# A two-layer trunk on eight cores: the order of groups and layers, and one layer's weights on the chip at a time

**Trace summary.** One profiled execution on the slowest core, in us unless ns is written; L12 is line 12 of the kernel. 1 busy time (PEld: TensorE's weight loads), 2 busy tenths in 40 slices (PEclk: granted clock), 3 DMA queues, 4 the chain that ended last, 5 costly groups with the idle time before them and its releaser, 6 DMA issues.

```text
span 445.3 us, 7273 instructions; the slowest of 8 cores (441.5 to 445.3 us)
## 1 busy us (share of the span) xinstructions
PE 420.8 (94%) x2228; PEld 195.4 (44%) x2271; DVE 296.5 (67%) x637; ACT 176.5 (40%) x296; POOL 155.0 (35%) x250
## 2 busy tenths in 40 slices
PE   2888999999999999999999999999999999999993
PEld 1433445444444444444444444444444444444442
DVE  2766646666985687966587666777657655776744
ACT  3434244375123733347233761046312560443244
POOL 8455001710026453651047282072003410463042
PEclk9899999999999999999999999999999999999997
DMA  7999999991607906730437005000050004430013
GB/s 199 172 174 168 215 242 217 177 163 32 99 6 138 182 17 134 201 138 2 69 104 282 22 8 93 8 29 4 1 96 0 0 2 46 97 141 26 3 49 142
DMA packets 36167, 43.43 MB, mean 98 GB/s; under 512 B 27616, under 2 KB 28160, under 8 KB 34560
## 3 DMA queue, kind: packets, MB, share of 16 engines
q0 software_dynamic: 4288, 20.45, 24.1%
q1 hardware_dynamic: 5344, 14.88, 10.9%
q10 hardware_dynamic: 26496, 7.62, 9.9%
HBM read 42.19 MB, written 10.09 MB: 117 GB/s over the span
## 4 chain that ended last, share of the span: by engine, by line
PE 76%; DMA 11%; POOL 4%; DVE 3%; issue 2%; ACT 2%; another core or an unknown queue 1%; ACTq 0%; DVEq 0%; POOLq 0%
PE pF L337 40%; PE pF L359 21%; DMA xg<-x 11%; PE pF L326 10%; PE pF L348 2%; PE pT L369 2%; PE pF L342 1%; POOL win L1158 1%; DVE Tt L886 1%; ACT vscr L590 1%; ACT hb L609 1%; PE pF L474 1%; DVE vn_sb L834 0%; POOL ssx L1174 0%
## 5 line engine op out<-in xcount | busy, mean ns | idle before, releaser
L337 PE MATMUL pF<-hT,win 128*128 128x512 bf16 x1000 | 228.8, 379 | 5.1 <-DMA win<-win_h 3.2
L337 PEld LDWEIGHTS pF<-hT,win 128*128 128x128 bf16 x1024 | 98.7, 98 | 119.5 <-issue 6.4
L359 PE MATMUL pF<-wout,mix 128*128 128x512 bf16 (+1 forms) x511 | 112.0, 376 | 1.2 <-DMA wout<-wout_h 0.6
L359 PEld LDWEIGHTS pF<-wout,mix 128*128 128x128 bf16 x520 | 50.5, 98 | 60.3 <-issue 1.9
L590 ACT ACTIVATE vscr<-xg 128x1024 bf16<-128x1024 f32 (+2 forms) x53 | 51.7, 975 | 52.6 <-DVE xg L918 35.0
L918 DVE TENSOR_TENSOR xg<-pF,xg 128x512 f32<-128x512 f32 (+1 forms) x65 | 43.2, 679 | 33.3 <-PE pF L359 33.1
L1172 POOL TENSOR_SCALAR ssx<-ssx 128x1 f32<-128x1 f32 (+3 forms) x24 | 13.8, 575 | 137.8 <-ACT vscr L590 137.3
L326 PE MATMUL pF<-win,hT 128*128 128x512 bf16 x248 | 56.3, 381 | 0.6 <-issue 0.3
L609 ACT ACTIVATE hb<-xg,ssx 128x1024 bf16<-128x1024 f32 x28 | 30.7, 1141 | 59.0 <-DMA hT<-hb 35.5
L631 ACT ACTIVATE vscr<-pF 128x512 f32<-128x512 f32 x32 | 19.1, 597 | 70.5 <-PE pF L326 55.1
L1172 POOL TENSOR_SCALAR ss<-ss 128x4 f32<-128x4 f32 (+1 forms) x34 | 9.5, 280 | 95.2 <-DVE ss L846 94.3
(11 more groups left out here) (105 smaller groups left out, 328.2 us busy)
## 6 DMA issues: line engine op xcount, KB each, us to landing
win<-win_h POOLq DMA_DIRECT2D x8, 1024.0 KB, 46.9
y<-xg SPq DMA_DIRECT2D x12, 512.0 KB, 3.4
xg<-x SPq DMA_DIRECT2D x9, 512.0 KB, 5.5
wout<-wout_h POOLq DMA_DIRECT2D x4, 1024.0 KB, 34.1
xg<-x POOLq DMA_DIRECT2D x7, 512.0 KB, 47.6
win<-win_h POOLq DMA_DIRECT2D x4, 256.0 KB, 13.3
win<-win_h POOLq DMA_DIRECT2D x2, 512.0 KB, 21.7
wout<-stp_h POOLq DMA_DIRECT2D x2, 480.0 KB, 57.1
```

The costliest lines, as they stand in the source:

```text
L337: r = h.matmul(out=pF[bank][:, :], lhsT=win[l][:, block, k, c * 128:(c + 1) * 128], rhs=hT[:, k, :], start=(k == 0), stop=(k == 7))
L359: r = h.matmul(out=pF[bank][:, 0:w], lhsT=mix[:, k, i * 128:(i + 1) * 128], rhs=wout[l][:, hf, k, c0:c0 + w], start=(k == 0), stop=(k == 7))
```

**Starting point.**

| what | value |
|---|---|
| median of runs | 446.68 us |
| profiled execution: its time / span of its slowest core | 446.9 / 445.3 us |
| spans of the eight cores | 441.5 to 445.3 us |
| TensorE matmul busy | 420.8 us (94%) |
| VectorE / ScalarE / GpSimd busy | 296.5 / 176.5 / 155.0 us |
| DMA moved | 43.43 MB, mean 98 GB/s |
| longest TensorE wait | 7.9 us at the head (on VectorE) |
| TensorE waits for input weights | 3.2 us, 2 times |

**Task.**

```python
def layer(x, past_pool, start_pos, norm_g, w_in, w_pool, pool_scale, v_norm_g, w_s, b_s, w_out):
    h = rmsnorm(x, norm_g)
    proj = jnp.einsum('btd,de->bte', h, w_in)      # a_in | a_gate | u | v | b_gate
    ...
    a_out = pool_mix(ctx, past_pool.shape[1], start_pos, w_pool, pool_scale) * jax.nn.silu(a_gate)
    vn = rmsnorm(v.reshape(B, T, N_HEADS_B, HEAD_DIM_B), v_norm_g.reshape(N_HEADS_B, HEAD_DIM_B))
    b_out = chunk_mix(u.reshape(B, T, N_HEADS_B, HEAD_DIM_B), vn, w_s, b_s).reshape(B, T, W_B)
    b_out = b_out * jax.nn.silu(b_gate)
    y = x + jnp.einsum('bte,ed->btd', jnp.concatenate([a_out, b_out], axis=-1), w_out)
    ...
for l in range(DEPTH):                             # DEPTH = 2, then a final rmsnorm
    yp, npp, nvp = layer(yp, empty_past, 0, *params)
    ys, nps, nvs = layer(ys, state_pool[l], PAST_LEN, *params)
```

**Change tried.** All four groups go through layer 0 and then all four through layer 1. `win` and `wout` are held once; layer 1's blocks are loaded over layer 0's in the fourth item and at the start of the fifth. `xg` holds all 16 tiles, so no slot is used twice, and the staging area lies in its last four. The sample rows go with items 2 and 5; tables of waits, and the order in which results are stored, follow.

```diff
@@ -33,7 +32,10 @@
 
 A_IN, A_GATE, U, V, B_GATE = range(5)
 
-ITEMS = [(2 * p + j, l) for p in range(NG // 2) for l in range(2) for j in range(2)]
+ITEMS = [(G, l) for l in range(2) for G in range(NG)]
+
+SAMPLE = {2: 0, 5: 1}
+PREPARE = {1: 0, 4: 1}
 LAST = len(ITEMS) - 1
 HF = (slice(0, 512), slice(512, 1024))
 
...
@@ -118,11 +120,11 @@
         def ps(name, shape, dt):
             return es.enter_context(nc.psum_tensor(name, list(shape), dt))
 
-        win = [sb(f"win{l}", [128, 5, 8, 512], BF16) for l in range(2)]
-        wout = [sb(f"wout{l}", [128, 2, 8, 512], BF16) for l in range(2)]
+        win = sb("win", [128, 5, 8, 512], BF16)
+        wout = sb("wout", [128, 2, 8, 512], BF16)
         wpool = sb("wpool", [128, 2, 4, 128], BF16)
         wsT = sb("wsT", [128, 2, 4, 128], BF16)
-        xg = sb("xg", [128, NSLOT, D], F32)
+        xg = sb("xg", [128, NT, D], F32)
         hb = sb("hb", [128, NHB, D], BF16)
         hT = sb("hT", [128, 8, GT], BF16)
         a_sb = sb("a_sb", [128, 2, AW], F32)
...
@@ -173,7 +175,7 @@
         ds_s = smpb[Q[3], 0:512]
 
 
-        stg = wout[1][:, :, :, :].rearrange("p a k e -> p (a k e)").bitcast(F32)
+        stg = xg[:, NT - TPG:NT, :].rearrange("p t d -> p (t d)")
         mask = stg[:, 0:128]
         identf = stg[:, 3200:3328]
         wsf = [stg[:, 128 + 512 * l:640 + 512 * l].rearrange("p (h i) -> p h i", h=4) for l in range(2)]
...
@@ -221,9 +213,16 @@
 
         def sync_program(h):
             sp = Once(h)
-            h.dma_start(out=xg[:, 0, :], in_=x_d[0:128, :]).then_inc(s["x_sp0"], 16)
+
+            def load_rows(G):
+                for t in range(TPG * G, TPG * G + TPG):
+                    h.dma_start(out=xg[:, t, :], in_=x_d[t * 128:t * 128 + 128, :]).then_inc(s[f"x{t}"], 16)
+
+            h.dma_start(out=xg[:, 0, :], in_=x_d[0:128, :]).then_inc(s["x0"], 16)
             h.dma_start(out=g_bc[:, 0:258], in_=bsr_d[:, :]).then_inc(s["ld_bias"], 16)
             sp.wait_ge(s["w_out0_1"], 16)
+            sp.wait_ge(s["x7"], 16)
+            load_rows(2)
             h.dma_start(out=xs_sb, in_=xs_d[:, :]).then_inc(s["ld_xs"], 16)
             h.dma_start(out=wb[:, :], in_=wb_d[0:1, :].broadcast_to([NS, 16])).then_inc(s["ld_wb"], 16)
             h.dma_start(out=vg_bc[:, 1, :], in_=vng_d[1]).then_inc(s["ld_vg1"], 16)
...
@@ -233,7 +232,10 @@
             sp.wait_ge(s["red_sum"], 8)
             for c in range(8):
                 h.dma_start(out=sv[:, :, 64 * c:64 * c + 64], in_=red[16 * c:16 * c + 16, :, :]).then_inc(s["ssum_moved"], 16)
-            sp.wait_ge(s["consts"], 14)
+
+            sp.wait_ge(s["consts"], 16)
+            sp.wait_ge(s["ssum_moved"], 128)
+            load_rows(3)
             h.dma_start(out=g_bc[:, :], in_=fng_d[0:1, :].broadcast_to([128, D])).then_inc(s["ld_fng"], 16)
             for l in range(2):
                 h.dma_start(out=pso_d[l][:, 0:PB - 1, :], in_=st_d[l][:, 1:PB, :]).then_inc(s["pso_out"], 16)
...
@@ -266,23 +264,18 @@
                 h.dma_start(out=pp_d[l], in_=halo[:, l, :, :].rearrange("p g t -> p (g t)")).then_inc(s["pp_out"], 16)
 
             sample_rows(0)
-            for G in range(2):
-                store(G, 0, 4 * G + 1)
-                store(G, 1, 4 * G + 2)
-                load(8 + 4 * G)
-                store(G, 2, 4 * G + 3)
-                load(9 + 4 * G)
-                store(G, 3, 4 * G + 4)
-                load(10 + 4 * G)
-                load(11 + 4 * G)
-                if G == 0:
-                    sp.wait_ge(s["smp_pool"], 10)
-                    h.dma_start(out=psc_bc, in_=psc_d[1:2, :].broadcast_to([NS, WA])).then_inc(s["ld_psc"], 16)
+            chunk_rows(0)
+            pool_rows(0)
+            sp.wait_ge(s["smp_pool"], 10)
+            sp.wait_ge(s["cvp_out"], 16)
+            h.dma_start(out=psc_bc, in_=psc_d[1:2, :].broadcast_to([NS, WA])).then_inc(s["ld_psc"], 16)
+            for i in range(TPG):
+                store(0, i, 1 + i)
             sample_rows(1)
-            chunk_rows(0)
+            for i in range(TPG):
+                store(1, i, 5 + i)
             sp.wait_ge(s["smp_dve"], 13)
             h.dma_start(out=ys_d[:, :], in_=xs_sb).then_inc(s["ys_out"], 16)
-            pool_rows(0)
             for i in range(TPG):
                 store(2, i, 9 + i)
             chunk_rows(1)
@@ -291,8 +284,7 @@
                 sp.wait_ge(s["tail_y_dve"], i + 1)
                 r0 = SEQ - GT + 128 * i
                 h.dma_start(out=y_d[r0:r0 + 128, HF[1]], in_=ytail[i][:, HF[1]]).then_inc(s["y_tail0_sp" if i == 0 else "y_tail"], 16)
-            for t in range(NSLOT):
-                sp.wait_ge(s[f"y_out{t}"], 32 if t < TPG else 16)
+            sp.wait_ge(s["y_out"], 192)
             sp.wait_ge(s["pso_out"], 64)
             sp.wait_ge(s["cvs_out"], 32)
             sp.wait_ge(s["cvp_out"], 32)
...
@@ -597,9 +589,9 @@
 
                 G, l = ITEMS[n + 1]
                 if l == 0:
-                    act.wait_ge(*x_landed(G, i))
+                    act.wait_ge(s[f"x{G * TPG + i}"], 16)
                 else:
-                    act.wait_ge(s["x_add"], 8 * n)
+                    act.wait_ge(s["x_add"], 8 * (n - NG + 2))
                 act.wait_ge(s["next_sq"], 4 * n + i)
                 square(x_rows(G, i), 4 * (n + 1) + i).then_inc(s["next_sq"], 1)
 
...
@@ -1309,36 +1305,46 @@
             pool.wait_ge(s["consts"], 7)
             for n, (G, l) in enumerate(ITEMS):
                 v_stage(n)
-                if n == 5:
+                if n == 6:
                     sample_root(2, 58, 21)
                     pool.wait_ge(s["smp_pool"], 22)
-                if n == 2:
-
-                    pool.wait_ge(s["consts"], 16)
-                    pool.wait_ge(s["ssum_moved"], 128)
+                if n == NG - 1:
+
+                    load_wpool(1)
+                    pool.wait_ge(s["v_mm"], 4 * n + 4)
+                    load_win(1, V, 0, 8, "w_v1")
+                if n == NG:
+                    pool.wait_ge(s["out_mm"], 8 * n)
                     load_wout(1, 0)
                     load_wout(1, 1)
                 a_stage(n)
+                if n == NG - 1:
+                    pool.wait_ge(s["a_mm"], 4 * n + 4)
+                    load_win(1, A_IN, 0, 8, "w_a1")
                 if n == 0:
-                    for block, name in ((V, "v"), (A_IN, "a"), (A_GATE, "ag"), (B_GATE, "bg"), (U, "u")):
-                        load_win(1, block, 0, 8, f"w_{name}1")
-                    load_wpool(1)
                     next_root(0, 0, 2, 1)
                     next_root(0, 2, 1, 2)
                     next_root(0, 3, 1, 3)
                 elif n < LAST:
                     next_root(n, 0, 4, 3 + n)
-                if n in (1, 3):
+                if n == NG - 1:
+                    pool.wait_ge(s["ag_mm"], 4 * n + 4)
+                    load_win(1, A_GATE, 0, 8, "w_ag1")
+                    pool.wait_ge(s["bg_mm"], 4 * n + 4)
+                    load_win(1, B_GATE, 0, 8, "w_bg1")
+                    pool.wait_ge(s["u_mm"], 4 * n + 4)
+                    load_win(1, U, 0, 8, "w_u1")
+                if n in PREPARE:
                     pool.wait_ge(s["next_rstd"], 3 + n)
-                    sample_root(n // 2, 56 + n // 2, 10 * (n // 2) + 1)
-                    pool.wait_ge(s["smp_pool"], 10 * (n // 2) + 2)
-                if n in (2, 4):
+                    sample_root(l, 56 + l, 10 * l + 1)
+                    pool.wait_ge(s["smp_pool"], 10 * l + 2)
+                if n in SAMPLE:
                     pool.wait_ge(s["next_rstd"], 3 + n)
-                    sample_v_root(n // 2 - 1)
-                    sample_pool_rows(n // 2 - 1)
-                    sample_chunk(n // 2 - 1)
-                    sample_mix(n // 2 - 1)
-                    pool.wait_ge(s["smp_pool"], 10 * (n // 2 - 1) + 10)
+                    sample_v_root(l)
+                    sample_pool_rows(l)
+                    sample_chunk(l)
+                    sample_mix(l)
+                    pool.wait_ge(s["smp_pool"], 10 * l + 10)
                 if l == 1 and n < LAST:
                     for i in range(TPG):
                         fin_root(n, i)
```

More of the change, by code:

```diff
@@ L25 @@
 NG = SEQ // GT
-NSLOT = 8
 NT = SEQ // 128
@@ L44 @@
 SEMAPHORES = (
-    [f"x_sp{s}" for s in range(NSLOT)] + [f"x_pool{s}" for s in range(NSLOT)]
+    [f"x{t}" for t in range(NT)]
     + ["w_v0_0", "w_v0_1", "w_v0_2", "w_v0_3", "w_a0_0", "w_a0_1", "w_ag0", "w_bg0", "w_u0"]
@@ L52 @@
     + ["ssum_moved"] + [f"hT_moved{i}" for i in range(TPG)] + ["s_moved"]
-    + [f"y_out{s}" for s in range(NSLOT)] + ["y_tail", "y_tail0_act", "y_tail0_sp", "pso_out", "cvs_out", "cvp_out", "pp_out", "ys_out"]
+    + ["y_out"] + ["y_tail", "y_tail0_act", "y_tail0_sp", "pso_out", "cvs_out", "cvp_out", "pp_out", "ys_out"]
     + ["warm", "tr_mm", "v_mm", "a_mm", "ag_mm", "bg_mm", "pool_mm", "u_mm", "ch_mm", "out_mm", "smp_mm"]
@@ L198, in build_program @@
```

(106 more changed lines are left out.)

4 lines of the change are left out of this document (2 added, 2 removed).

**Estimate beforehand.** The prediction took TensorE to bound the kernel: 446.7 us plus 1 us of stall, less up to 0.5 us for quieter queues, gave 447.2 us, range 445.6 to 450.5.

**Effect.** Run time went up by 1.1%.

The changed kernel takes 451.42 us (median of four runs, 450.80 to 452.21) against 446.68 us: ratio 1.0112, 95% interval 1.0082 to 1.0142, about 5.0 us slower (0.0112 x 446.68). The profiled execution of the changed kernel took 451.16 us; the slowest core's span is 449.6 us, the spans of the eight cores run from 444.7 to 449.6 us.

The account below looks back on a forecast made before the run.

Parts of the forecast that it names:

- TensorE as the bound: Middle items of 51 to 52 us: matmuls leave 0.4 us idle, so the change can save next to nothing there.
- every reloaded block in time: Layer 1's loads from the fourth item: V, A, gates have most of an item, U about 30 us; none should stop TensorE.
- the strongest way to the other side: Fifth item: output blocks issued 8 us in, landing after 34.1 us or more, miss the 38 us mark by 5 to 15; 457 us.
- The collision between the U block and the transposes: Fourth item's out stage: U's load starts with the next rows' transposes; 1 us of stall, once.
- a slack of 3 to 4 us: Time left between the transposes-to-gain chain and the end of the out stage of about 14 us.
- sharing the engines for 5 us: At the out stage, U's 1,024 KB load, about 5 us alone, may stretch the transpose chain by 3 to 6 us.
- up to 0.5 us for quieter queues: Saving subtracted in the forecast's sum for quieter DMA queues: up to 0.5 us.

**Why the prediction was wrong.**

**Main cause.** The change starts the load of layer 1's U block at the moment when the next rows are transposed by DMA, behind a B gate block that is still in flight. The first transpose then lands 12.5 us after issue instead of 3.3, the chain of scaling, last transpose and gain (VectorE's scaling of the transposed rows) overruns the 14 us output stage, and TensorE waits 2.9 to 4.8 us at the start of the fifth item, on every core. The kernel took 451.42 us where 447.2 were forecast. With plain copies of the same rows in the transposes' place, the old order took 447.39 us and the changed kernel 454.63 us; with the U block alone moved behind the copies it took 446.73 us, ratio 0.9975 to the kernel before, against 0.9979 for the old order with copies. Adding the loads to the old order gave 458.76 us.

**Right: what bounds the kernel, and that the reloads themselves arrive in time.** The prediction had TensorE as the bound and every reloaded block in time. TensorE's busy time stayed (421.7 against 420.8 us), and on none of the eight cores does it wait for a weight block from 150 us on. What it gave as the strongest way to the other side, output blocks that land 34.1 us or more after issue and stop TensorE, did not happen: they landed after 13.3 us.

**Right: where it would hurt.** The collision between the U block and the transposes was named, with a slack of 3 to 4 us before the chain would stop TensorE.

**Wrong: its size.** The step that failed is "sharing the engines for 5 us may stretch the chain by 3 to 6 us, so I put 1 us of stall on it". TensorE waited 3.8 us on the slowest core, not 1. Two numbers in the step were off. First, one block was taken as 5 us of an otherwise idle DMA. In fact the five input blocks left within 26.7 us (189.15 to 215.80), while the engines moved 130 to 190 GB/s, and each took 10 to 13 us to land. GpSimd also held the A gate block back by a wait of 7.23 us for ScalarE's squares, but whether that cost anything is not shown: B gate and U left as soon as TensorE had used their blocks. At the transposes' issue there was B gate's rest and all of U to come, until about 227.3 us: 11.5 us, not 5. Second, sharing was taken as roughly even. In the changed kernel the first transpose landed only when the last block had: at 228.15 us, 0.9 us after it. With copies and whole blocks it is the same: block and first copy landed near 231.9 and 232.7 us, and with U late the B gate block at 224.1 and the first copy at 225.1. The last transpose left 14.4 us after the output stage began instead of 5.3, so the chain came 9.1 us later, not 3 to 6; the waits are 3.8 us of that, and the slack took the other 5.3. The slack was thus put too low, which hid part of the error.

**Missing: the clock.** After the idle stretch the granted clock fell to 0.50 for about 2 us on the slowest core and two others (6 matmuls in 2 us instead of 11), and 24 matmuls took 7.03 us instead of 5.34, 1.7 us more. The forecast priced the wait alone.

**No gain to set against it.** The "up to 0.5 us for quieter queues" isn't seen: TensorE was busy for 51.58 of 52 us from 171 to 223 us, before and after.

**How far this is shown.** That the reloads cause the wait, and the U block's moment in particular, is shown with copies in the transposes' place; that moving U would free the true transposes as well is inferred, since the first of them is held in the same way (12.5 against 14.6 us) and at the same point. Whether U would cost anything without the B gate block in flight ahead of it was not run. Why a small transfer lands so late is not settled. The packets go about one to one between the two queues (46 small of 91 in 220 to 222 us). The Trainium skill, page "DMA: Bandwidth & Descriptors", section "Queues, rings and completion order", states that each DMA engine goes round its queues packet by packet, and that one of its packets holds about 9 to 17 descriptors; the counts agree with turns, and leave open how long one is. With weights in 1 KB pieces the copies got some six times as many packets through from 224 to 228 us (554 against 95), but by 231 us no more than with whole blocks (1,481 against 1,527 since 221 us), and landed no sooner (15.0 against 14.7 us). So that run neither proves nor excludes turns as the cause. The same section states that a transfer's completion count is written only after every earlier write of that DMA engine, across its queues. That fits the 0.8 to 1.0 us by which transpose and copies followed the whole block. But with the small pieces the first copy landed 1.5 us before the last piece (232.5 against 234.0 us), so following the last weights is no fixed order, and no run here separates that rule from one slow engine among the 16.

**What to carry to other kernels.**

A weight block that is off the critical path can still set it: ask which small transfers on the path are in flight with it, and count the whole backlog that the DMA has at that moment, not the one block. When a load is wanted 30 us later, let it wait for the short moves' landing; here, with copies in the transposes' place, one wait did it (454.63 to 446.73 us).

**What the runs showed that was not expected.**

- Small transfers landed about 1 us after the last whole block in flight (12.5 us after issue for the first transpose, 14.7 for the copies, 7.3 with the U block held back, 3.5 with B gate and U held back). Cutting the block's rows to pieces of an eighth left them no sooner (15.0 us), though the first copy then came before the last piece.
- The issue is held too: the three transposes took ScalarE's queue 12.19 us to issue instead of 4.04 to 4.11, and the three copies 11.58 instead of 2.10, so nothing behind them in ScalarE's order can start. Here that cost nothing by itself: the next work, the fourth tile's scaling, waits for the first landing (228.15 us), and the issue had ended at 227.86.
- On three of the eight cores about 2.9 us without matmuls was followed by about 2 us at half the granted clock; on the other five a wait as long left the clock at 1.00.
